# Moving the weight splits, transposes and norm steps between engines at the stage boundaries of a two-block transformer kernel

**Trace summary.** How to read it: one execution, slowest core, us unless ns; L and a number is a source line. 1 busy time by engine, 2 the same in 40 slices (tenths; PEclk the granted TensorE clock), 3 DMA queues, 4 the chain that set the end, 5 groups by cost and what they waited for, 6 DMA issues and landing times.

```text
span 1735.4 us, 22922 instructions
## 1 busy us (share of the span) xinstructions
PE 1678.5 (97%) x8699; PEld 1262.6 (73%) x8699; DVE 828.3 (48%) x1648; ACT 599.1 (35%) x1210; POOL 523.2 (30%) x594
## 2 busy tenths in 40 slices
PE   7988999999999999999999999999999999999998
PEld 4554447478786668888888888887667888888886
DVE  7999766344236764232222245533774423232324
ACT  3233342252226654312121234233664322222222
POOL 1011001131205563706050525110564461505050
PEclk9999999998999999999999999999999999999999
DMA  6314130135211003332323313622000433233321
GB/s 198 74 25 92 43 121 1 28 110 170 73 50 50 2 1 99 108 97 97 94 90 96 97 40 110 182 62 97 2 2 1 122 110 97 91 92 97 97 85 49
DMA packets 181950, 136.74 MB, mean 79 GB/s; under 512 B 33719, under 2 KB 151218, under 8 KB 181842
## 3 DMA queue, kind: packets, MB, share of 16 engines
q1 hardware_dynamic: 175548, 128.06, 25.0%
q10 hardware_dynamic: 6294, 7.22, 1.8%
HBM read 131.00 MB, written 2.10 MB: 77 GB/s over the span
## 4 chain that ended last, share of the span: by engine, by line
PE 79%; DVE 12%; DMA 3%; issue 2%; ACT 2%; POOL 2%; ACTq 0%; SPq 0%; POOLq 0%; DVEq 0%
PE ps L420 19%; PE ps L419 19%; PE ps L421 19%; PE ps L1843 4%; PE ps L1859 3%; PE ps L1874 3%; PE ps L1054 3%; PE ps L1731 1%; DMA WR<-in_cmp_w_v 1%; DMA WR<-in_w_up 1%; PE ps L962 1%; PE ps L1043 1%; DVE BIG L1266 1%; PE ps L461 1%; DVE BIG L1245 1%
## 5 line engine op out<-in xcount | busy, mean ns | idle before, releaser
L409 DVE TENSOR_TENSOR WR_R<-WR,WH_MLP 128x1024 fp32r<-128x1024 f32 x128 | 159.4, 1246 | 489.3 <-ACT WH_MLP L403 489.3
L421 PE MATMUL ps<-HT_R,WR_R 128*128 128x512 f32 (+1 forms) x832 | 313.6, 377 | 0.0
L403 ACT ACTIVATE WH_MLP<-WR 128x1024 fp32r<-128x1024 f32 x128 | 136.0, 1062 | 503.2 <-PE ps L421 496.9
L2381 POOL TENSOR_TENSOR BIG<-BIG 128x512 f32<-128x512 f32 x64 | 100.4, 1568 | 380.3 <-ACT BIG L2085 380.2
L420 PE MATMUL ps<-HL_MLP,WH_MLP 128*128 128x512 f32 (+1 forms) x576 | 213.8, 371 | 0.0
L419 PE MATMUL ps<-HT_R,WH_MLP 128*128 128x512 f32 (+1 forms) x576 | 213.2, 370 | 0.0
L420 PE MATMUL ps<-WR_R,uT_hi 128*128 128x512 f32 x512 | 203.3, 397 | 0.0
L421 PE MATMUL ps<-WH_MLP,uT_lo 128*128 128x512 f32 x512 | 202.1, 395 | 0.0
L419 PE MATMUL ps<-WH_MLP,uT_hi 128*128 128x512 f32 x512 | 200.0, 391 | 0.0
L421 PEld LDWEIGHTS ps<-HT_R,WR_R 128*128 128x128 f32 x832 | 157.1, 189 | 31.4
L1966 ACT ACTIVATE BIG<-ps 64x512 f32<-64x512 f32 (+3 forms) x124 | 71.7, 580 | 177.0 <-PE ps L421 162.2
(11 more groups left out here) (343 smaller groups left out, 2871.1 us busy)
## 6 DMA issues: line engine op xcount, KB each, us to landing
WR<-in_w_up SPq DMA_DIRECT2D x64, 512.0 KB, 4.1
WR<-in_w_down SPq DMA_DIRECT2D x64, 512.0 KB, 3.7
WR<-in_w_in SPq DMA_DIRECT2D x36, 512.0 KB, 5.3
WR<-in_w_out SPq DMA_DIRECT2D x6, 2048.0 KB, 8.0
WR<-in_w_in SPq DMA_DIRECT2D x5, 2048.0 KB, 9.2
WR<-in_cmp_w_k SPq DMA_DIRECT2D x2, 2048.0 KB, 8.4
WR<-in_cmp_w_v SPq DMA_DIRECT2D x2, 2048.0 KB, 8.3
X<-in_x SPq DMA_DIRECT2D x4, 512.0 KB, 5.1
```

The costliest lines, as they stand in the source:

```text
L403: nc.scalar.activation(hi, whole, ACT.Copy).then_inc(sem.w_hi, 1)
L409: nc.vector.tensor_tensor(lo, whole, hi.bitcast(F32), ALU.subtract).then_inc(sem.w_lo, 1)
L421: return nc.tensor.matmul(out_, w[1], x[0], start=False, stop=stop)
L2381: pool_link(nc.gpsimd.tensor_tensor(r, r, r, ALU.mult))
```

**Old kernel.**

- median of 3 runs: 1743.18 us (1737.17 to 1745.83)
- profiled execution: 1737.17 us, its span in the trace 1735.4 us
- TensorE busy: 1678.5 us, 97% of the span
- VectorE, ScalarE, GpSimd busy: 828.3 us (48%), 599.1 us (35%), 523.2 us (30%)
- chain that ended last: TensorE 79%, VectorE 12%, DMA 3%, the rest 2% or less each
- mean granted TensorE clock: 0.989 of full speed

**Reference program.**

```python
def rms_norm(x, g):
    return x * rsqrt(mean(x * x, axis=-1) + EPS) * g

x = first_block(x, ...)          # ends in: x = x + rms_norm(mixed @ w_out, post_norm_g)
for l in range(2):               # second block
    h = rms_norm(x, g_pre_mix[l])
    nq, kc, vc, ksel, vsel, kwin, vwin, gates, fq, fk, fv, ff = split(h @ w_in[l])
    # compressed keys and values: gelu(blocks @ w1 + b1) @ w2 + b2
    mix = concat([nsa_mixer(...), fox_mixer(fq, fk, fv, ff)]) @ w_out[l]
    x = x + rms_norm(mix, g_post_mix[l])
    h = rms_norm(x, g_pre_mlp[l])
    y = square(relu(h @ w_up[l])) @ w_down[l]
    x = x + rms_norm(y, g_post_mlp[l])
```

**Change tried.** In GpSimd's and VectorE's programs the low parts of the four "n1" weight tiles of each layer are now computed by GpSimd: at the first boundary all four between `norm_lo(1)` and `post_factor(2)`, at the second two each after `post_factor(0)` and `post_factor(1)`. In the first block's last stage the transposes of tiles 0 and 1 come one output product later. At the second boundary the order on ScalarE, VectorE and GpSimd is rearranged around the splits, the evacuations and the low parts of the norm. `hidden_repeated` becomes the head of `compressed` on VectorE, behind the splits 10 to 15, and ScalarE's two row transfers for the forget gates stand ahead of the evacuation of projection 16.

```diff
--- before.py
+++ after.py
@@ -406,7 +406,9 @@
 
             u, hi, lo, whole = parts_of(l, j)
             eng.wait_ge(sem.w_hi, NSPLIT * l + j + 1)
-            nc.vector.tensor_tensor(lo, whole, hi.bitcast(F32), ALU.subtract).then_inc(sem.w_lo, 1)
+            if j == 4 or l and j == 0:
+                eng.wait_ge(sem.w_lo, NSPLIT * l + j)
+            (nc.gpsimd if j < 4 else nc.vector).tensor_tensor(lo, whole, hi.bitcast(F32), ALU.subtract).then_inc(sem.w_lo, 1)
 
         def split(pe, l, j):
 
@@ -585,7 +587,7 @@
             norm_hi(act, v, low, 2)
             norm_hi(act, v, low, 3)
 
-        def mix_to_norm_pool(pool, w, low):
+        def mix_to_norm_pool(pool, w, low, weights):
 
             v = w + 1
             for t in range(2):
@@ -593,6 +595,7 @@
                 norm_rstd(pool, v, t)
             norm_lo(pool, v, low, 0)
             norm_lo(pool, v, low, 1)
+            weights()
             for t in range(2, T):
                 post_factor(pool, w, t)
                 norm_rstd(pool, v, t)
@@ -1071,9 +1074,9 @@
                 if e >= 4:
                     half_product(e, 4)
                 half_product(e, 0).then_inc(sem.out_ps, 1)
-                if e == 4:
+                if e == 5:
                     norm_transpose(pe, 1, 0)
-                if e == 5:
+                if e == 6:
                     norm_transpose(pe, 1, 1)
 
 
@@ -1395,7 +1398,7 @@
                     .then_inc(sem.at_o, 1)
             for m in range(T):
                 mix1_copy(dve, 4 + m, AT_BANK[m], R_AO, 0)
-            mix_to_norm_dve(dve, 0, HL_IN, lambda i: split_lo(dve, 0, i))
+            mix_to_norm_dve(dve, 0, HL_IN, lambda i: None)
 
         def mix1_copy(dve, i, bank, row, k0):
 
@@ -1645,7 +1648,7 @@
                     pool.wait_ge(sem.mixer_sq, T * o + m + 1)
                     pool_link(nc.gpsimd.tensor_scalar(ams[:, m:m + 1], ass[:, o, m:m + 1], 1.0 / WIDE, EPS, ALU.mult, ALU.add))
                     nc.gpsimd.tensor_tensor(ars[:, o, m:m + 1], ams[:, m:m + 1], neghalf[:, 0:1], ALU.pow).then_inc(sem.mixer_rstd, 1)
-            mix_to_norm_pool(pool, 0, HL_IN)
+            mix_to_norm_pool(pool, 0, HL_IN, lambda: [split_lo(pool, 0, j) for j in range(4)])
 
 
 
@@ -2031,17 +2034,16 @@
                 if n >= 12:
                     split_hi(act, l, n + 4)
 
+            act.wait_ge(sem.ff_cum, 2 * (l + 1))
+            act.wait_ge(sem.aug_ones, l + 1)
+            act.dma_start(fk[HD:HD + 1, :, :], ffc[:]).then_inc(sem.ff_rows, 16)
+            act.dma_start(fq[HD + 1:HD + 2, :, :], ffz[:]).then_inc(sem.ff_rows, 16)
             for n in range(16, 24):
                 evacuate(n)
                 if n < 20:
                     split_hi(act, l, n + 4)
                 if n - 16 < T:
                     cmp_exp(n - 16)
-                if n == 16:
-                    act.wait_ge(sem.ff_cum, 2 * (l + 1))
-                    act.wait_ge(sem.aug_ones, l + 1)
-                    act.dma_start(fk[HD:HD + 1, :, :], ffc[:]).then_inc(sem.ff_rows, 16)
-                    act.dma_start(fq[HD + 1:HD + 2, :, :], ffz[:]).then_inc(sem.ff_rows, 16)
 
             def mix_hi(k):
 
@@ -2092,17 +2094,17 @@
             squares = lambda t: norm_square(act, v + 2, t, (sem.x_new, T * (w0 + 1) + t + 1))
             for e in range(4):
                 q(e)
-            q(4)
             split_hi(act, l + 1, 0)
             split_hi(act, l + 1, 1)
+            q(4)
             squares(0)
-            q(5)
             split_hi(act, l + 1, 2)
             split_hi(act, l + 1, 3)
+            q(5)
             squares(1)
             q(6)
+            squares(2)
             norm_hi(act, v + 2, HL_IN, 0)
-            squares(2)
             q(7)
             norm_hi(act, v + 2, HL_IN, 1)
             squares(3)
@@ -2133,13 +2135,11 @@
                     last = nc.vector.tensor_tensor(qrT[:, m - 2, :], rcos[:, m % 2, :], rsin[:, m % 2, :], ALU.add)
                 last.then_inc(sem.rot, 1)
 
-            def hidden_repeated():
+            def compressed():
                 dve.wait_ge(sem.hid, 4 * l + 4)
                 for j in range(2):
                     last = nc.vector.tensor_copy(hidr[:, j, :, :, :], hidv[:, j, :, None, :].to_broadcast([P, KVG, 4, 32]))
                 last.then_inc(sem.hid_rep, 1)
-
-            def compressed():
                 dve.wait_ge(sem.kc_ps, l + 1)
                 for o in range(2):
                     r = slice(HD * o, HD * o + HD)
@@ -2207,8 +2207,6 @@
             rotate(1)
             for j in range(10, 16):
                 split_lo(dve, l, j)
-                if j == 11:
-                    hidden_repeated()
             compressed()
             for m in range(2, 6):
                 rotate(m)
@@ -2291,24 +2289,20 @@
                 return
             add_outputs(dve, l, *LAST_HALF, [0])
             post_gained(dve, w, 4)
-            split_lo(dve, l + 1, 0)
-            split_lo(dve, l + 1, 1)
             post_add(dve, w, 0)
             add_outputs(dve, l, *LAST_HALF, [1])
             norm_scale(dve, v + 2, 0)
             post_gained(dve, w, 5)
             post_add(dve, w, 1)
-            split_lo(dve, l + 1, 2)
-            split_lo(dve, l + 1, 3)
             add_outputs(dve, l, *LAST_HALF, [2])
             norm_scale(dve, v + 2, 1)
-            norm_evacuate(dve, v + 2, 0, HL_IN)
             post_gained(dve, w, 6)
             post_add(dve, w, 2)
+            norm_evacuate(dve, v + 2, 0, HL_IN)
             add_outputs(dve, l, *LAST_HALF, [3])
-            norm_evacuate(dve, v + 2, 1, HL_IN)
             norm_scale(dve, v + 2, 2)
             post_gained(dve, w, 7)
+            norm_evacuate(dve, v + 2, 1, HL_IN)
             post_add(dve, w, 3)
             norm_evacuate(dve, v + 2, 2, HL_IN)
             norm_scale(dve, v + 2, 3)
@@ -2374,7 +2368,7 @@
                     mix_lo(MIX_LO.index(u))
             for k in range(len(MIX_LO), KD):
                 mix_lo(k)
-            mix_to_norm_pool(pool, w0, HL_MLP)
+            mix_to_norm_pool(pool, w0, HL_MLP, lambda: None)
             for f in range(NF):
                 pool.wait_ge(sem.relu, NF * l + f + 1)
                 r, i = relu[:, f % 2, :], f % FG
@@ -2387,16 +2381,14 @@
                 for t in range(T):
                     post_factor(pool, w0 + 1, t)
                 return
-            post_factor(pool, w0 + 1, 0)
-            norm_rstd(pool, v + 2, 0)
-            post_factor(pool, w0 + 1, 1)
-            norm_rstd(pool, v + 2, 1)
-            post_factor(pool, w0 + 1, 2)
-            norm_lo(pool, v + 2, HL_IN, 0)
-            norm_rstd(pool, v + 2, 2)
-            post_factor(pool, w0 + 1, 3)
-            norm_lo(pool, v + 2, HL_IN, 1)
-            norm_rstd(pool, v + 2, 3)
+            for t in range(T):
+                post_factor(pool, w0 + 1, t)
+                if t < 2:
+                    split_lo(pool, l + 1, 2 * t)
+                    split_lo(pool, l + 1, 2 * t + 1)
+                norm_rstd(pool, v + 2, t)
+                if t >= 2:
+                    norm_lo(pool, v + 2, HL_IN, t - 2)
             norm_lo(pool, v + 2, HL_IN, 2)
             norm_lo(pool, v + 2, HL_IN, 3)
```

**Outcome.** The kernel now needs 1.1% more time.

The changed kernel took 1760.55 us (median of 4 runs, 1759.38 to 1762.97) against 1743.82 us before (median of 4). The two medians lie 16.7 us apart; the ratio of the executions is 1.0107, 95% interval 1.009 to 1.0126, so about 18.7 us slower, and the means of all executions in this document, 21 after and 55 before, lie 18.9 us apart. The forecast was 1753 us, slower by 10 us. The profiled execution took 1759.15 us with a span of 1757.2 us.

A forecast was written before the change was run, and what follows sets the result against it. TensorE, busy for 97% of the span, was taken as the bound, so only its idle time counted. First boundary 5, second boundary 4 and layer 1's copy 1 sum to 10 us slower: 1753 us, range 1745 to 1761.

The forecast's parts named there:

- The direction and what bounds the kernel: Whole kernel: only TensorE's idle time at the two boundaries and what the change adds counts; chance of slower 0.58.
- The two boundaries: First boundary: fourth product starts about 5 us later behind tile 2's late transposes; second: evacuation and low parts late, 4 us.
- The row transfers: ScalarE, ahead of projection 16's evacuation: moving them costs nothing, as the evacuation they hold up has spare banks.
- The copy of the hidden values: Layer 1: the copy now comes behind four splits of 5.72 us, and the compressed values wait about 1 us.
- The strongest way to end not slower: GpSimd reaches tile 2's factor in time, VectorE's freed time shortens both norm chains: 1741 us; chance of faster 0.05.

**Why the prediction was wrong in size.**

**The cause.** The change is 18.7 us slower (1.0107, 1.009 to 1.0126) because four separate places each make TensorE, which is busy for 97% of the span, wait where it had not: the two stage boundaries, VectorE's copy that repeats the hidden values for the compressed values, and ScalarE's two row transfers for the forget gates. With only the two stage boundaries changed the kernel took 1.0050 times as long (1.0023 to 1.0078, 8.7 us); with only the copy of the hidden values and the row transfers moved, inside the layers, 1.0044 times (1.0021 to 1.0067, 7.7 us). Together that is 16.4 of the 18.7 us; the rest is within the intervals. At equal clock, that is with each execution's mean granted clock taken out by one line fitted to all executions (13.9 us for 0.01 of clock), the four parts alone cost 2.2, 3.6, 4.3 and 4.3 us (each ± 1.1), a sum of 14.4, and the whole 15.0 ± 0.9, as far as that common line holds for it.

**The direction and what bounds the kernel: right.** The prediction said that only what makes TensorE idle counts, and that the moved weight splits put GpSimd's small but urgent steps behind large ones. They did: the wait of 1.57 us for the fourth split went, and one of 4.21 us came. What it left out is TensorE's clock. And two of the four places where TensorE idles lie inside the layers, not at the boundaries.

**The two boundaries, 5 and 4 us forecast: right in size, 8.7 us measured, but only in part as waits.** At the first the four splits were put at 5.6 us and the chain from tile 2's factor to the scaled tile at 5.4 us; the trace shows 5.53 us, and 5.3 us from 362.06 to 367.4. At the second, tile 0's evacuation did slip behind tile 2's residual add, and TensorE waited 5.09 us instead of 0.53; tile 1's low part did stand behind tile 3's norm, but TensorE waited only 0.49 us for it, less than the 1.57 us before. The sum counted delays of the last product, and these came out: in the traces the fourth product starts 15.1 us after the first instead of 10.4, so 4.7 us late for 5 forecast, and at the second boundary the products that follow the four start 21.0 us after tile 1's transposes instead of 15.4, so 5.6 us late for 4 forecast. But only 2.6 and 3.5 us of these are waits; the other 2 us each are products that ran at half clock behind the waits, which the prediction did not name. With the boundaries changed alone the cost at equal clock is 5.5 ± 1.1 us, and about 3.3 us more go with a mean clock of 0.9827 instead of 0.9851. So that this term matched is in part luck.

**The row transfers, 0 us forecast: the first step that failed.** The prediction said that the evacuation of projection 16, which ScalarE's two row transfers now hold up, has spare banks, so they cost nothing. TensorE did not wait for that evacuation; what stands behind it in ScalarE's order had too little slack. The evacuation starts 2.96 us late, about half for the ones that GpSimd fills in first and half for issuing the transfers themselves, and with it move a weight split, the table load and the first exponential of the compressed scores. TensorE waits 1.85 us in one layer, 3.6 us in both, and with this part alone the kernel is 4.3 ± 1.1 us slower at equal clock (its ratio, 1.0005 with 0.9985 to 1.0025, shows no difference by itself). The check that was missing is to follow every later instruction of the blocked engine and not only the first. The Trainium skill (page "PSUM — Partial Sum Buffer", section "Engine vs sequencer instructions") says that the queues of ScalarE, VectorE and GpSimd are strictly first in, first out; the trace agrees, as ScalarE's exponential came at 479.18 us, only after the evacuation, with its scores ready since 474.9.

**The copy of the hidden values, 1 us forecast: the second step that failed.** VectorE's copy of the hidden values, which the change puts behind four weight splits, was said to delay the compressed values by 1 us, in layer 1 only. TensorE waits for it in both layers, 4.6 to 4.8 us in all when the row transfers are moved too and 3.5 us when the copy is moved alone, which cost 4.3 ± 1.1 us at equal clock (ratio 1.0021, 0.9995 to 1.0046). Two things were missed. First, layer 0 looked as if it had slack: there the four splits ended at 429.51 us and TensorE came to the compressed products at 430.26, 0.75 us later. Part of that gap was chance, as TensorE's clock had stood at half just before in this execution:

```profile
405.40:419.00 13.60, 13.60 (x56) 12.28 (x56) 3.68 (x4) 4.52 (x6) 0.00 (x0) 0.50 0.68 173
```

This is a stretch of the kernel before (from:to, length, busy time and instructions of TensorE, its weight loads, VectorE, ScalarE, GpSimd, then the granted clock, the DMA share and GB/s). Where this half-clock stretch is absent TensorE arrives 1.4 us before the splits end and waits 2.4 us. But where it is present the wait is there too, 1.7 to 2.2 us. Second, the copy takes 1.55 us in its new place instead of 0.48, more than the gap of 0.75 us, and GpSimd is multiplying beside it. With the copy and the row transfers moved and nothing else, in layer 0 without the half-clock stretch, VectorE, GpSimd and TensorE:

```profile
429.28 1.55 DVE L2138 COPY hidr<-hidv 128x256 f32<-128x256 f32 x2
...
427.01 3.48 POOL L2341 TENSOR_TENSOR BIG<-BIG,cos 128x512 f32<-128x512 f32 x2 [26.39 <-ACT BIG L1966]
...
430.89 1.10 PE L1744 MATMUL ps<-w2v,hidr 128*128 128x64 f32 x8 [2.39 <-DVE hidr L2138]
```

and with the copy alone moved, in layer 0 with such a stretch just before:

```profile
437.47 1.10 PE L1744 MATMUL ps<-w2v,hidr 128*128 128x64 f32 x8 [1.79 <-DVE hidr L2139]
```

These are TensorE's waits in layer 0, where none was forecast.

**The strongest way to end not slower** was that GpSimd would reach tile 2's factor in time and VectorE's freed time would shorten the norm chains. It did not: VectorE was idle for 6.12 us ahead of tile 2's residual add, waiting for GpSimd's factor. VectorE was not the engine that set the pace of that chain.

**What stays open.** Why the clock is lower with the change is not isolated. In the profiled execution after the change a stretch at half clock begins in or just behind five of the six new waits (near 365, 437, 491, 1058 and 1133 us); together they are 30.6 of its 53.9 us at half clock, summed over slices of 1 us. The profiled execution before had 39.7 us, but 13.6 of them in the hidden products of layer 0, where the one after had none. So the new waits bring half clock with them, and elsewhere it comes and goes; how much of the mean difference of 0.0027 is theirs no run tells.

**What to carry to other kernels.**

When work is moved from a half-idle engine to another half-idle one, price its place in the order, not its share: each small step of a chain that waits behind the moved block is late by up to the whole block. Follow every instruction behind a moved wait on its own engine, not only the first. A gap of under 1 us between two engines in one trace is not slack: the bounding engine may have been slow just before it, and the moved instruction may take longer in its new place. Look at another layer or another execution, and at what the other engines do there.

**What the hardware showed beyond what was expected.**

VectorE and GpSimd hold each other up. Beside two weight splits on GpSimd the residual add took 2.44 us instead of 1.29, and the pair of splits 3.80 us instead of the 2.8 that half of the undisturbed four (5.53 us) make. Each lost 1.0 to 1.2 us, most of one instruction of the other, as if the two ran in turn; in the chain of the second boundary the residual adds of tiles 0 and 1 took 1.15 us longer each. (Before, those of tiles 2 and 3 had taken 1.82 and 2.30 us, beside the norm's low parts.) The Trainium skill (page "SBUF — State Buffer", section "Who interferes with whom") says that a VectorE instruction with two SBUF inputs contends with a GpSimd instruction that reads SBUF, and that a VectorE instruction in a two-port mode, which a copy can enter, and a GpSimd instruction block each other for the whole instruction; the trace agrees, with 2.44 against 1.29 us for the add and 1.55 against 0.48 us for the copy.

TensorE's granted clock fell from full (2.4 GHz) to half (1.2 GHz) in the waits of 4.2 and 5.1 us, and stayed there for some us of the work behind them. After the wait of 1.57 us in the kernel before it stayed at full. Waits between these gave both: in the kernel with only the copy moved it fell after the wait of 1.71 us in layer 1 and not after the 1.79 us in layer 0. After the change, around both waits:

```profile
363.00:367.40 4.40, 0.23 (x2) 0.00 (x0) 2.06 (x3) 1.72 (x4) 1.64 (x5) 0.76 1.19 302
367.40:370.00 2.60, 2.56 (x12) 2.56 (x13) 2.48 (x4) 0.58 (x1) 0.58 (x2) 0.50 0.48 121
...
1056.00:1059.00 3.00, 0.00 (x0) 0.00 (x0) 2.68 (x4) 1.97 (x6) 2.47 (x4) 0.86 1.12 309
1059.00:1062.00 3.00, 1.78 (x7) 1.78 (x8) 2.58 (x5) 1.23 (x2) 2.06 (x4) 0.50 1.20 293
```

and before, around the shorter one:

```profile
357.30:359.20 1.90, 0.33 (x4) 0.10 (x2) 1.81 (x2) 0.73 (x1) 0.00 (x0) 1.00 1.14 331
359.20:365.00 5.80, 5.80 (x46) 5.72 (x46) 2.19 (x4) 1.66 (x4) 3.60 (x4) 1.00 0.94 227
```

The clock moves the time as much as the whole change does: among the executions of the unchanged kernel mean clocks of 0.980 and 0.993 went with 1747.9 and 1729.6 us.
